# Modulation rows as float32 products with unsplit weights, in quarters of the array's columns

### Which function is being tuned?

```python
silu_c = jax.nn.silu(c)
silu_cc = jax.nn.silu(c_ctx)[None]
mod = jnp.split((silu_c @ ada_w[l] + ada_b[l])[:, None, :], N_MOD, axis=-1)      # ada_w: 1024 x 6144
mod_c = jnp.split((silu_cc @ ada_w[l] + ada_b[l])[:, None, :], N_MOD, axis=-1)
t_ctx = mixer_inputs(modulate(rmsnorm(xc, norm_mix_g[l]), mod_c[0], mod_c[1]), ...)
t_lat = mixer_inputs(modulate(rmsnorm(x, norm_mix_g[l]), mod[0], mod[1]), ...)
x = x + mod[2] * mixer_output(t_lat, context_states(t_ctx), rows, *mix_w)
x = x + mod[5] * peer(modulate(rmsnorm(x, norm_ffn_g[l]), mod[3], mod[4]), *peer_w)
```

### Which lines change?

The modulation's tiles are marked `as_is`: they are not split, TensorE reads the raw buffer itself, and the buffer is loaded again once TensorE has used it. Each row is made by eight float32 products instead of sixteen fp32r ones; block k of the inner dimension goes to partitions 32(k % 4) to 32(k % 4) + 31 of the bank, so that four partial sums stand in the four quarters. The copy takes all 128 partitions, and `comb` adds the four quarters when the row is turned.

```diff
+        def weights(srcs, as_is=False):
             stream.extend(srcs)
+            plain.extend(as_is for _ in srcs)
             return len(stream)
+        def split_before(n):
+            return n - sum(plain[0:n])
         def sp_weights(sp):
             for n, src in enumerate(stream):
-                sp.wait_ge(s_lo, n - NRAW + 1)
+                if n >= NRAW:
+                    if plain[n - NRAW]:
+                        sp.wait_ge(s_used, n - NRAW + 1)
+                    else:
+                        sp.wait_ge(s_lo, split_before(n - NRAW) + 1)
                 sp.e.dma_start(raws[n % NRAW][:, 0:src.shape[1]], src).then_inc(s_raw[n % NRAW], 16)
         def act_high(act, times=1):
...
-                if n < len(stream):
+                if n < len(stream) and not plain[n]:
...
         def dve_low(dve, times=1):
...
-                if n < len(stream):
+                if n < len(stream) and not plain[n]:
...
         def pe_weight(pe):
...
-            pe.wait_ge(s_lo, n + 1)
-            return pairs[n % NPAIR]
+            if plain[n]:
+                pe.wait_ge(s_raw[n % NRAW], 16 * (n // NRAW + 1))
+                return raws[n % NRAW]
+            p = split_before(n)
+            pe.wait_ge(s_lo, p + 1)
+            return pairs[p % NPAIR]
...
-        mod_used = {b: weights([I["ada_w"][b, q4] for q4 in range(4)]) for b in range(4)}
+        mod_used = {b: weights([I["ada_w"][b, q4] for q4 in range(4)], True) for b in range(4)}
         def pe_mod_row(pe, b, bank):
             for q4 in range(4):
-                hi, lo = pe_weight(pe)
-                for k in (2 * q4, 2 * q4 + 1):
-                    c = slice(512 * (k % 2), 512 * (k % 2) + 512)
-                    if k == 0:
-                        pe.e.matmul(bank[0:4, :], sil4[:, k, :], hi[:, c], start=True, stop=False)
-                    t = pe.e.matmul(bank[0:2, :], sil4[:, k, 0:2], lo[:, c], start=False, stop=False)
-                    if k:
-                        t = pe.e.matmul(bank[0:4, :], sil4[:, k, :], hi[:, c], start=False, stop=k == KT - 1)
+                w = pe_weight(pe)
+                for j in range(2):
+                    k = 2 * q4 + j
+                    g = 32 * (k % 4)
+                    t = pe.e.matmul(bank[g:g + 32, :], silc[:, 2 * k:2 * k + 32], w[:, 512 * j:512 * j + 512], start=k < 4,
+                                    stop=k > 3)
                 t.then_inc(s_used, 1)
         def pe_mod_turn(pe, b, bank):
...
-                t = pe.e.matmul(bank[:, 2 * n:2 * n + 2], mrow[0:4, 128 * n:128 * n + 128], comb[0:4, :], start=True,
+                t = pe.e.matmul(bank[:, 2 * n:2 * n + 2], mrow[:, 128 * n:128 * n + 128], comb, start=True,
                                 stop=True)
...
-            act.e.activation(mrow[0:4, :], bank[0:4, :], ACTF.Copy).then_inc(s_row, 1)
+            act.e.activation(mrow, bank, ACTF.Copy).then_inc(s_row, 1)
```

More of the change, by code:

```diff
@@ L154, in gains @@
             return [col(name, at + k) for k in range(KT)]
-        stream = []
+        stream, plain = [], []
         s_raw = [sem(f"raw{i}") for i in range(NRAW)]
@@ L162, in build @@
         n_hi, n_lo, n_pe = [0], [0], [0]
-        def weights(srcs):
+        def weights(srcs, as_is=False):
             stream.extend(srcs)
+            plain.extend(as_is for _ in srcs)
             return len(stream)
+        def split_before(n):
+            return n - sum(plain[0:n])
         def sp_weights(sp):
             for n, src in enumerate(stream):
-                sp.wait_ge(s_lo, n - NRAW + 1)
+                if n >= NRAW:
[3 more added lines that the diff above has]
+                        sp.wait_ge(s_lo, split_before(n - NRAW) + 1)
                 sp.e.dma_start(raws[n % NRAW][:, 0:src.shape[1]], src).then_inc(s_raw[n % NRAW], 16)
@@ L177, in act_high @@
                 n_hi[0] += 1
-                if n < len(stream):
-                    w = stream[n].shape[1]
+                if n < len(stream) and not plain[n]:
+                    w, p = stream[n].shape[1], split_before(n)
                     act.wait_ge(s_raw[n % NRAW], 16 * (n // NRAW + 1))
-                    act.wait_ge(s_used, n - NPAIR + 1)
-                    act.e.activation(pairs[n % NPAIR][0][:, 0:w], raws[n % NRAW][:, 0:w], ACTF.Copy).then_inc(s_hi, 1)
+                    if p >= NPAIR:
+                        act.wait_ge(s_used, max(j for j in range(n) if split_before(j + 1) == p - NPAIR + 1 and not plain[j]) + 1)
+                    act.e.activation(pairs[p % NPAIR][0][:, 0:w], raws[n % NRAW][:, 0:w], ACTF.Copy).then_inc(s_hi, 1)
         def dve_low(dve, times=1):
@@ L187, in dve_low @@
                 n_lo[0] += 1
-                if n < len(stream):
-                    w = stream[n].shape[1]
-                    hi, lo = pairs[n % NPAIR]
-                    dve.wait_ge(s_hi, n + 1)
+                if n < len(stream) and not plain[n]:
+                    w, p = stream[n].shape[1], split_before(n)
+                    hi, lo = pairs[p % NPAIR]
+                    dve.wait_ge(s_hi, p + 1)
                     dve.e.tensor_tensor(lo[:, 0:w], raws[n % NRAW][:, 0:w], hi[:, 0:w].bitcast(F32),
@@ L324, in build @@
         hcl = list(zip(*hcR))
-        silc = alloc(16)
-        sil4 = alloc_r(32).rearrange("p (k j) -> p k j", j=4)
-        sil3 = silc.rearrange("p (k j) -> p k j", j=2)
+        silc = alloc(2 * KT + 30)
         comb = alloc(2)
@@ L441, in pe_first @@
             pe.wait_ge(s_cst, 32)
-            pe.wait_ge(s_sil, 3)
+            pe.wait_ge(s_sil, 1)
             pe.wait_ge(s_set, 1)
@@ L477, in act_first @@
             act.wait_ge(s_cst, 32)
-            act.e.activation(silc, col("c", 0, 16), ACTF.Silu).then_inc(s_sil, 1)
-            act.wait_ge(s_sil, 1)
-            act.e.activation(sil4[:, :, 0:2], sil3, ACTF.Copy).then_inc(s_sil, 1)
+            act.e.activation(silc[:, 0:2 * KT], col("c", 0, 16), ACTF.Silu).then_inc(s_sil, 1)
             act.wait_ge(s_lb, 3)
@@ L506, in dve_first @@
         def dve_first(dve):
+            dve.e.memset(silc[:, 2 * KT:], 0.0)
             dve.e.memset(eps, EPS)
@@ L510, in dve_first @@
             dve.wait_ge(s_cst, 32)
-            dve.e.tensor_tensor(comb[0:4, :], ident[0:4, 0:2], ident[0:4, 2:4], ALU.add)
+            dve.e.tensor_reduce(comb, ident.rearrange("p (g q) -> p q g", g=4)[:, 0:2, :], AX, ALU.add)
             dve.e.tensor_tensor(fg1, col("fin_g", 0, 8), col("n1", 0, 8), ALU.mult)
@@ L522, in dve_first @@
             dve.e.tensor_tensor(e1, l1, lb, ALU.subtract).then_inc(s_lb, 1)
-            dve.wait_ge(s_sil, 2)
-            dve.e.tensor_tensor(sil4[:, :, 2:4], sil3, sil4[:, :, 0:2].bitcast(F32), ALU.subtract).then_inc(s_sil, 1)
             for v in scm + [sc2]:
@@ L665, in build @@
                 in_ring(("mr", j), s_row, j + 1)
-                mod_used[j] = weights([I["ada_w"][j, q4] for q4 in range(4)])
+                mod_used[j] = weights([I["ada_w"][j, q4] for q4 in range(4)], True)
             if j + 1 < 8:
```

### What does the profiler show before the change?

One profiled execution on the slowest core, in us unless ns is written; L12 is line 12 of the kernel. 1 busy time (PEld: TensorE's weight loads), 2 busy tenths in 40 slices (PEclk: granted clock), 3 DMA queues, 4 the chain that ended last, 5 costly groups with the idle time before them and its releaser, 6 DMA issues.

```text
span 4918.9 us, 56960 instructions
## 1 busy us (share of the span) xinstructions
PE 4669.9 (95%) x23084; PEld 3699.5 (75%) x23084; DVE 2581.9 (52%) x4439; ACT 1881.7 (38%) x2808; POOL 190.5 (4%) x354
## 2 busy tenths in 40 slices
PE   7999888999998899999999999998999999989999
PEld 4877666778877778888888788566788888766887
DVE  5555545445898856664444543443443443357442
ACT  5656444332336632322222432353432322256331
POOL 0000000000000011210000000000000000000000
PEclk8999998999999999999999999998999999989999
DMA  4222223323436765653443333211233333311332
GB/s 154 65 66 89 66 79 110 115 84 111 135 122 178 204 208 186 189 161 119 121 124 111 91 98 91 69 59 51 85 99 92 97 99 91 129 41 31 99 93 84
DMA packets 269653, 528.19 MB, mean 107 GB/s; under 512 B 149116, under 2 KB 149380, under 8 KB 268752
## 3 DMA queue, kind: packets, MB, share of 16 engines
q1 hardware_dynamic: 109584, 390.22, 25.5%
q0 software_dynamic: 28320, 97.63, 6.1%
q10 hardware_dynamic: 131488, 36.70, 2.9%
HBM read 465.96 MB, written 58.52 MB: 107 GB/s over the span
## 4 chain that ended last, share of the span: by engine, by line
PE 87%; DVE 7%; ACT 3%; issue 2%; DMA 1%; DVEq 0%; SPq 0%; POOL 0%; ACTq 0%; POOLq 0%
PE bank L206 26%; PE bank L207 26%; PE bank L208 26%; PE bank L1342 1%; PE bank L1897 1%; PE bank L1925 1%; DVE arena L2003 1%; DVE arena L1567 1%; PE bank L1802 1%; PE bank L1909 1%; DVE r L192 1%; PE bank L780 1%; DMA gates_dram<-arena 1%; DVE arena L1051 1%; DMA arena<-in_ada_w_dram 0%
## 5 line engine op out<-in xcount | busy, mean ns | idle before, releaser
L206 PE MATMUL bank<-r,r 128*128 128x512 f32 (+2 forms) x5792 | 2276.9, 393 | 40.4 <-DVE r L283 8.8
L207 PE MATMUL bank<-r,r 128*128 128x512 f32 (+2 forms) x5792 | 2254.6, 389 | 0.0
L208 PE MATMUL bank<-r,r 128*128 128x512 f32 (+2 forms) x5792 | 2254.2, 389 | 0.0
L192 DVE TENSOR_TENSOR r<-arena,r 128x1024 fp32r<-128x1024 f32 (+2 forms) x751 | 902.8, 1207 | 1002.9 <-ACT r L182 1002.3
L206 PEld LDWEIGHTS bank<-r,r 128*128 128x128 f32 x5792 | 1098.3, 190 | 295.1 <-issue 53.4
L207 PEld LDWEIGHTS bank<-r,r 128*128 128x128 f32 x5792 | 1098.5, 190 | 234.8 <-issue 6.0
L208 PEld LDWEIGHTS bank<-r,r 128*128 128x128 f32 x5792 | 1097.4, 189 | 234.7
L182 ACT ACTIVATE r<-arena 128x1024 fp32r<-128x1024 f32 (+2 forms) x751 | 776.7, 1041 | 1246.1 <-PE bank L208 1212.3
L1583 DVE SCALAR_TENSOR_TENSOR arena<-bank,arena 128x512 f32<-128x512 f32 x256 | 188.4, 748 | 171.4 <-PE bank L208 171.4
L1759 DVE TENSOR_TENSOR arena<-arena,bank 128x512 f32<-128x512 f32 x88 | 60.6, 689 | 214.9 <-PE bank L208 209.0
L1435 ACT ACTIVATE r<-arena 128x512 fp32r<-128x512 f32 x128 | 81.0, 633 | 237.5 <-DVE arena L1617 237.5
(11 more groups left out here) (326 smaller groups left out, 3209.0 us busy)
## 6 DMA issues: line engine op xcount, KB each, us to landing
arena<-in_pu_dram SPq DMA_DIRECT2D x128, 512.0 KB, 3.7
arena<-in_pv_dram SPq DMA_DIRECT2D x128, 512.0 KB, 3.7
arena<-in_wf_dram SPq DMA_DIRECT2D x64, 512.0 KB, 3.7
gates_dram<-arena ACTq DMA_DIRECT2D x8, 4096.0 KB, 24.3
arena<-gates_dram POOLq DMA_DIRECT2D x128, 256.0 KB, 3.0
arena<-in_ada_w_dram SPq DMA_DIRECT2D x48, 512.0 KB, 4.5
arena<-in_f1g_dram SPq DMA_DIRECT2D x44, 512.0 KB, 3.6
arena<-in_f1u_dram SPq DMA_DIRECT2D x44, 512.0 KB, 3.6
```

The lines of the kernel that those rows point to most:

```text
L192: dve.e.tensor_tensor(lo[:, 0:w], raws[n % NRAW][:, 0:w], hi[:, 0:w].bitcast(F32), ALU.subtract).then_inc(s_lo, 1)
L206: pe.e.matmul(o, l[0], r[0], start=start, stop=False)
L207: pe.e.matmul(o, l[0], r[1], start=False, stop=False)
L208: return pe.e.matmul(o, l[1], r[0], start=False, stop=stop)
```

### How long did it take before?

| | before |
|---|---|
| time, median of 3 runs (lowest to highest) | 4920.78 us (4917.53 to 4923.93) |
| profiled execution: its own time | 4920.69 us |
| profiled execution: span | 4918.9 us |
| TensorE busy, share of the span | 4669.9 us, 95% |
| VectorE busy | 2581.9 us, 52% |
| ScalarE busy | 1881.7 us, 38% |
| chain that ended last, by engine | TensorE 87%, VectorE 7%, ScalarE 3%, issue 2%, DMA 1% |
| high part of a tile on ScalarE, mean of one | 1041 ns (751 of them) |
| low part of a tile on VectorE, mean of one | 1207 ns (751 of them) |
| load of a 512 KB tile, issue to landing, median | 3.7 us (`wf`), 4.5 us (`ada_w`) |
| granted TensorE clock over the span | 0.976 |

### What happened to the run time?

About level: a run takes 0.15% less time than it did.

| | before | after |
|---|---|---|
| time, median of 20 runs each | 4922.0 us | 4914.32 us (4910.48 to 4919.99) |
| ratio to the kernel before | 1 | 0.9985, 95% interval 0.9979 to 0.9991 |
| profiled execution, span | 4918.9 us | 4911.1 us |

The change saves 7.7 us by the medians, 0.15%. One of the twenty runs before took 20615 us; it does not move the median. TensorE's share of the span did not move. Of the page of the changed kernel: span, busy time of the engines, the chain that ended last, and the splits' two groups (line, engine, operation, count, then busy us and mean ns, then idle before). Forty-eight of 751 splits are gone on each of VectorE and ScalarE, about 56 and 48 us of work.

A forecast was written before the change was run, and what follows sets the result against it. The prediction took TensorE to bound the stage (87% of the chain of waits); 4 us from the last four rows, 11 from rows 4 to 7 and 5 from the opening made 20 us, hence 4901 us, range 4884 to 4916.

The forecast's parts named there:

- A row costs TensorE about 2.5 us instead of 3.98: Each of twelve modulation rows: eight float32 products on quarters of the array's columns take about 2.5 us, giving 1.5 us.
- 1.06 had been put: TensorE's modulation rows: a 512-column float32 product alone was put at 1.06 us, 0.54 on halves, perhaps 0.3 on quarters.
- The way to the other side: All twelve rows: if quarters give nothing beyond full width, a row costs 8.5 us, ending about 4932 us; slower 0.06.
- the 16 us set against it: In the slower case, the part of the forecast saving that doesn't hang on the products' speed: 16 us.
- The opening gives 5 us: Opening's four rows: TensorE starts at 20.40 though the first tile is there at 17.94; with later split waits gone, 5 us.
- Rows 4 to 6 give 2.5 us each: Mixer: TensorE's 4.18 us split wait goes, the next tile is ready at 465.5 instead of 467.99; 2.5 us a row.
- the 3.4 forecast: Mixer row 7, the fourth of rows 4 to 7: a gain of 3.4 us, making 11 us for the four.
- Rows 8 to 11 keep 1.1 us each: Last four mixer rows: of 1.5 us a row, evacuation behind late tiles' splits eats part; 1.1 us kept each, 4 us.

### Why was the prediction off?

The forecast was a saving of 20 us, to 4901 us (4884 to 4916), with 0.78 on faster by over 0.2%. Measured were 4914.3 us and 7.7 us, 0.15%: the right side, less than half the size, just inside the range, and in the band within 0.2% that had been given 0.16. Below, the lead is how much earlier TensorE starts the same product than in the kernel before, read from one trace of each, and the turning of a row is its turning to columns, later in the same head.

**Main cause.** The new form does speed up every modulation row, but in the mixer nothing of it reaches the end. In rows 4 to 11 the changed kernel wins 11.2 us from the rows' starts to their turnings and loses 13.5 us between them. With only the opening's four rows changed the kernel took 4912.4 us, as good as with all twelve (4914.3). Two things give the gain back. First, the four modulation tiles now hold all four raw buffers until TensorE has used them, so the next tiles load late, and ScalarE and VectorE, which run in program order, stand at the splits of these tiles with the rest of the head behind them. The trace shows the first: between 300 and 850 us the queue that issues the loads waited 327.9 us for the row products of TensorE. Second, these tiles take four places in the three-tile lookahead although they need no split, so the tile behind them is split at the last moment, behind VectorE's state updates. With the mixer rows reading a tile already in SBUF and the splits left in their places (32 tiles not loaded, so 17 MB of traffic less as well) the kernel took 4893.2 us; with the four places gone from the lookahead too, 4875.8. That is about 20 us for each. How much of the first part is the traffic and how much the held buffers no run told apart; the trace speaks for the buffers. The loads behind rows 6 and 9 were issued 1.1 us after the row's start and landed 3.6 and 4.0 us later, no slower than the medians before of 3.7 and 4.4 us for these weights; with the 32 tiles not loaded the medians of the same two kinds of load were 4.1 and 4.8 us, against 4.3 and 4.9 in the changed kernel.

**A row costs TensorE about 2.5 us instead of 3.98.** Right in kind, and better: 1.85 us. With all eight products on the same 32 columns a row took 6.98 us, 0.87 us a product where 1.06 had been put, so the quarters run 3.8 times as fast. The page "TensorE: Matmul & The Clock Gate" of the Trainium skill, in "Measured speedup vs the span model", has 2.38 times for three column tiles; the trace agrees in kind, with 3.8 times for four. The way to the other side, quarters that give nothing, had been put at 4932 us: without them the kernel took 4930.3. That is near by luck: a row took 6.98 us and not 8.5, so the twelve cost 36 us more than before and not 54, while the 16 us set against it were not there; in the trace of that run the mixer began 2.6 us later than before, where 5 us had been credited to the opening.

**The opening gives 5 us.** Right in kind, a little small: TensorE starts at 17.69 instead of 20.40 us, and the mixer begins 7.0 us earlier. With only the opening changed the kernel was 9.2 us faster by the medians.

**Rows 4 to 6 give 2.5 us each.** This is the first step that failed. The chain was right: load after the first use, landing, two halves of the split, 7.1 us after the row's start as forecast, 7.15 measured (the forecast's terms add up to 465.25 us, not the 465.5 that it wrote), and the first product after row 6 is 2.4 us further ahead than the row's start was. The loads are not the only bound there: with the loads in time and the splits left in their places TensorE still waited 4.2 us there instead of 5.2, for VectorE's split behind the state updates. What failed is that the 2.4 us were counted as kept. TensorE comes out of the wait with products 0.43 us apart instead of 0.23, the lower of the clock's two levels (granted clock 0.50). The stretch at that level is as long as before, 5.9 us for 5.7, but before, 3.4 us of it fell on the row's own last eight products, which are gone; now all of it falls on the next tile's. Those 3.6 us more at half speed cost 1.8 us. By the turning of row 6 only 0.6 us of the 2.4 is left, in rows 4 and 5 1.1 and 1.0. The sum took 7.5 us for the three; 2.7 were there. Row 7 gave 3.2 of the 3.4 forecast.

**Rows 8 to 11 keep 1.1 us each.** From start to turning they do: 0.9, 0.9, 2.0 and 1.4 us. The step that failed most is that this was taken as kept. Between turning and next row the lead fell by 2.9 us after row 8, 3.5 after row 9 and 4.5 after row 10. At row 9 ScalarE stood 4.41 us for a load, so its squares of the head's output began 7 us after TensorE had ended it (1 us before the change), and TensorE's next wait grew from 5.67 to 10.45 us. With the 32 tiles not loaded and the splits left in their places the three falls came to 1.6 us together instead of 10.8. The forecast followed the late tiles as far as the row's copy and not to what stands behind the copy in the same programs. With the copy put ahead of the splits on ScalarE alone the kernel took 4904.7 us, 9.7 less, but the three falls still came to 10.4 us.

**What the profiled pair shows beyond this.** The lead falls by 3.4 us between the mixer's first product and row 4, and grows by 6.4 us after the turning of row 11, mostly in code that the change leaves alone. In the profiles of four variants with the same new opening the first loss is at most 0.4 us, so it isn't the change's; but their leads at the mixer's first product spread from 5.2 to 9.1 us, and with only the opening changed the lead grew by 7.3 us after the turning of row 11. The cause in each execution is open, and the medians are what counts for sums of this size.

### What carries over to other kernels?

Freeing a tile of its preparation changes when its buffer comes free: from the end of the preparation, well ahead of the product, to the product itself. Count the buffers again for the tiles behind it, and count the lookahead in tiles that need work, not in tiles. And follow a late load to the end of every in-order program that waits for it: what stands behind the wait is paid too, two or three steps later, in a wait under another name.

### What did the runs show of the hardware?

- Eight float32 products of 512 columns with 32 output partitions took 6.98 us on one strip of the array (0.87 us each) and 1.85 us on four strips in turn; an fp32r product started every 0.23 us. So one float32 product costs 3.8 fp32r ones, and the four strips give nearly all of it back. The Trainium skill, "FP8 and Floating Point Precision", section "TensorE Precision Notes", counts four passes for true FP32. The trace nearly agrees, with 3.8 times.
- Three hi/lo pairs in place of four, with a raw buffer more in the same memory, made the kernel before 6.4% slower (5237.3 us). With splits called three tiles ahead of TensorE, the third tile's split then has to wait for the pair that TensorE reads: ScalarE's waits for TensorE ahead of the high parts grew from 1212.3 us (325 times) to 2232.7 us (609 times). That this is the whole cause was argued and not tried.
- After a wait of 5.2 us TensorE ran at a granted clock of 0.50 for 5.9 us and then at 1.00; before the change it was 5.7 us after a wait of 4.18 us. So these waits cost more than their own length: work that takes 3 us at the full level took 5.9.
